# Moving gated attention's state chain into the projection's block, and state-space activations to their projection

**Profiler page.** How to read it: one execution, slowest core, us unless ns; L and a number is a source line. 1 busy time by engine, 2 the same in 40 slices (tenths; PEclk the granted TensorE clock), 3 DMA queues, 4 the chain that set the end, 5 groups by cost and what they waited for, 6 DMA issues and landing times. The chain is left out here.

```text
span 3619.4 us, 35011 instructions
## 1 busy us (share of the span) xinstructions
PE 3346.4 (92%) x12642; PEld 1891.8 (52%) x12642; DVE 1600.5 (44%) x2838; ACT 765.7 (21%) x1556; POOL 266.4 (7%) x372
## 2 busy tenths in 40 slices
PE   8995599999997899999999999698999998989998
PEld 3443247544474344444444444335544498868886
DVE  6882715893355111111111110556526288644553
ACT  1102312112113011010010010225544266120001
POOL 1000021000001000000000000100000187000000
PEclk9995699999998999999999999799999999999998
DMA  8860028212115999999999995413323101312220
GB/s 264 300 211 25 14 108 317 80 70 70 47 53 210 399 401 400 397 393 398 396 394 401 394 393 220 146 48 94 120 95 115 34 25 39 131 69 71 93 94 24
DMA packets 204253, 683.62 MB, mean 189 GB/s; under 512 B 15974, under 2 KB 27832, under 8 KB 171356
## 3 DMA queue, kind: packets, MB, share of 16 engines
q1 hardware_dynamic: 179340, 607.83, 44.7%
q0 software_dynamic: 14576, 48.71, 3.8%
q10 hardware_dynamic: 10208, 25.37, 1.9%
HBM read 628.63 MB, written 53.23 MB: 188 GB/s over the span
## 5 line engine op out<-in xcount | busy, mean ns | idle before, releaser
L2604 PE MATMUL bank<-moe_gu,all_hT 128*128 128x512 f32 x1024 | 445.2, 595 | 10.6 <-PEq L136 9.4
L2886 DVE TENSOR_SCALAR all_hT<-bank 128x512 f32<-128x512 f32 x48 | 33.2, 692 | 798.9 <-PE bank L2610 637.4
L2604 PEld LDWEIGHTS bank<-moe_gu,all_hT 128*128 128x128 f32 x1024 | 195.3, 191 | 256.2 <-issue 254.8
L2626 PE MATMUL bank<-moe_gu,all_hT 128*64 128x512 f32 x1024 | 222.6, 592 | 1.5 <-issue 1.5
L1922 PE MATMUL bank<-all_hT,early_w 128*128 128x512 f32 x512 | 220.2, 592 | 0.0
L2646 PE MATMUL bank<-moe_dn,moe_rows 128*128 128x512 f32 x480 | 210.0, 595 | 4.2 <-ACT moe_rows L2781 4.2
L1922 PEld LDWEIGHTS bank<-all_hT,early_w 128*128 128x128 f32 x512 | 97.3, 190 | 122.0 <-issue 122.0
L1984 DVE SCALAR_TENSOR_TENSOR b_conv<-conv_ya,all_table,b_conv 128x512 f32<-128x512 f32 x240 | 159.4, 748 | 0.0
L2626 PEld LDWEIGHTS bank<-moe_gu,all_hT 128*64 128x64 f32 x1024 | 76.4, 137 | 144.8 <-issue 144.8
L2646 PEld LDWEIGHTS bank<-moe_dn,moe_rows 128*128 128x128 f32 x480 | 90.0, 190 | 115.3 <-issue 107.6
L3956 PE MATMUL bank<-hg_qs,hg_ks 128*128 128x64 f32 x896 | 114.3, 279 | 19.7 <-ACT hg_ks L3845 13.8
(11 more groups left out here) (837 smaller groups left out, 5389.2 us busy)
## 6 DMA issues: line engine op xcount, KB each, us to landing
moe_gu<-in_w_gu_dram SPq DMA_DIRECT2D x128, 2048.0 KB, 14.6
moe_dn<-in_w_dn_dram SPq DMA_DIRECT2D x62, 2048.0 KB, 14.2
early_w<-in_w_in_dram SPq DMA_DIRECT2D x13, 2048.0 KB, 9.0
expert_rows<-b_z POOLq DMA_DIRECT2D x49, 512.0 KB, 20.5
mods_w<-in_w_mod_dram SPq DMA_DIRECT2D x48, 512.0 KB, 5.3
mods_w<-in_ada_w_dram SPq DMA_DIRECT2D x48, 512.0 KB, 5.1
late_w<-in_w_up_dram SPq DMA_DIRECT2D x8, 2048.0 KB, 9.0
late_w<-in_w_down_dram SPq DMA_DIRECT2D x8, 2048.0 KB, 7.8
```

Of the source, the lines that this page charges most:

```text
L2604: mm = nc.tensor.matmul(B[bank][:], xb2[:, k, :], gu[:, q, kk, col:col + HALF], start=(k == 0), stop=False)
L2626: mm = nc.tensor.matmul(B[bank][part, :], xb1[:, k % 4, k // 4, :], gu[:, 4 + q, kk, col + h * HALF:col + (h + 1) * HALF], start=(k == 0), ...
L2886: vec.tensor_scalar(g, gate[:], SWIGLU_LIMIT, None, ALU.min).then_inc(clipped, 1)
```

**Timings so far.**

| | before |
|---|---|
| median (range) of 2 runs | 3618.32 us (3616.84 to 3619.79) |
| profiled execution: its time / span | 3621.61 us / 3619.4 us |
| busy: PE, DVE, ACT | 3346.4 (92%), 1600.5 (44%), 765.7 us (21%) |
| mean DMA rate | 189 GB/s |
| a choice round on DVE, mean: MAX8, MATCH_REPLACE8, its value load | 636, 616, 92 ns |
| DVE SCALAR_TENSOR_TENSOR 48x2048 / 48x96 (states, x24) | 2284 ns / 5.47 us in all |
| ACT function 48x2048 / table load | 1909 / 1283 ns |
| ACT activation of a state-space tile, 128x512 | 7.45 us for 12 |

**Reference program.**

```python
def gla_mixer(q, k, v, glog):               # 4 heads, dk 48, dv 96, chunks of 64 tokens
    b = jnp.cumsum(gf, axis=2)              # gf: log_sigmoid(gz @ w2 + b2) / 16, by chunk
    qe = qf * jnp.exp(b) * (dk ** -0.5)
    ke = kf * jnp.exp(-b)
    kd = kf * jnp.exp(b[:, :, -1:] - b)
    A = jnp.where(tril, jnp.einsum('bnihd,bnjhd->bnhij', qe, ke), 0.0)
    o_intra = jnp.einsum('bnhij,bnjhv->bnihv', A, vf)
    U = jnp.einsum('bnjhd,bnjhv->bnhdv', kd, vf)
    # S[c] = exp(b_last)[c] * S[c-1] + U[c]  (scan over the 8 chunks)
    o_inter = jnp.einsum('bnihd,bnhdv->bnihv', qe, S_prev)
    return o_intra + o_inter                # then rmsnorm, times silu(gate)

def dsa_mixer(...):                         # per block of 128 queries
    score = jnp.where(key_pos <= query_pos, score, -inf)
    _, idx = lax.top_k(score, 128)          # attention is over these keys alone

def ssd_mixer(z, xbc, ...):                 # third block
    xbc = jax.nn.silu(depthwise_conv_centred(xbc, conv_w) + conv_b)   # 5 taps
    xm, bm, cm = jnp.split(xbc, ...)        # then y = xh * d_skip, scores = cc . bc, scans both ways
```

**Modification.** Heads 0, 1 and 2, 3 are laid at rows 0 and 64 of a tile, so that two heads share one instruction (112 rows). A class `GatedChain` holds the gated attention up to its states; its steps are called from the projection's streams after given tiles (TensorE, ScalarE) and weight groups (VectorE). A class `Choice` holds the index rounds; 34 of 48 stay in the projection, 14 run in the gated attention's block. `ssd_prepare` is gone: its transposes, copies and skip product lie in `ssd_inputs`, whose activations go between the copies. The raw tiles get 8 places in turn in place of 12.

```diff
+class GatedChain:                       # ROWS = 112, PAIRS = 2, banks 5 and 6
+    def gates(self, pe, evicted):       # w2 x gz, two heads into one bank
+    def bias(self, act, free, units): ...   # z = bank + bias, x2
+    def logs(self, act): ...            # Abs, Exp, Ln over [112, 2, 512]
+    def sums(self, dve):
+        dve.wait_ge(self.logged, 3)
+        # min(z, 0) - log; one scan per pair; kd = b_last - b per pair
+    def decays(self, act): ...          # three Exp over [112, 2, 512]
+    def weigh(self, dve):
+        dve.wait_ge(self.decayed, 3)
+        # kd *= k, q *= e, k *= z, each over [112, 2, 512]
+    def turn(self, pe): ...             # 8 transposes of 112 rows
+    def copy(self, dve): ...            # 2 copies of 128x448
+    def update(self, pe, i): ...        # 16 matmuls of 64 tokens a pair
+    def chain(self, dve, i):
+        dve.wait_ge(self.updates, i + 1)
+        # S[c] = e_last[c] * S[c-1] + U[c], 7 steps a pair, two heads in one
+
 def projection(...):
-    kinds ... [("pair", h) for h in range(GLA_H)]
+    kinds ... [("gq", 0), ("gq", 1), ("gk", 0), ("gk", 1)]
+    GATES_AFTER, DECAYS_AFTER, TURN_AFTER, UPDATE_AFTER = 10, 15, 19, (21, 25)
+    ROUNDS_HERE = choice.ROUNDS - TOPK // 8 + 2
+    SUMS_AFTER, WEIGH_AFTER, COPY_AFTER, CHAIN_AFTER = 11, 14, 16, (18, 21)
     # tensor, after tile n
+                if n == GATES_AFTER:
+                    pe.wait_ge(relued, U)
+                    chain.gates(pe, copied)
+                elif n == TURN_AFTER:
+                    chain.turn(pe)
+                elif n in UPDATE_AFTER:
+                    chain.update(pe, UPDATE_AFTER.index(n))
     # scalar, after tile n
+                if n == GATES_AFTER + 1:
+                    chain.bias(act, weighed, U)
+                    chain.logs(act)
+                elif n == DECAYS_AFTER:
+                    chain.decays(act)
     # vector
             for g in range(3 + U // 2, mods.count):
                 mods.accumulate(dve, g)
-                for _ in range(4):
-                    next(choice, None)
-            for _ in choice:
-                pass
+                if g == SUMS_AFTER:
+                    chain.sums(dve)
+                elif g == WEIGH_AFTER:
+                    chain.weigh(dve)
+                elif g == COPY_AFTER:
+                    chain.copy(dve)
+                elif g in CHAIN_AFTER:
+                    chain.chain(dve, CHAIN_AFTER.index(g))
+                choice.rounds(dve, (ROUNDS_HERE * (g - 2 - U // 2)) // (mods.count - 3 - U // 2))

 def gated_attention(...):
     # tensor: gates, turns and updates gone; scores first
     # vector: log-sigmoid, sums, weights, copies and states gone
             for h in range(GLA_H):
-                dve.wait_ge(pe_done, PE_U + 1 + h)
+                dve.wait_ge(scores, h + 1)
                 nc.vector.tensor_tensor(AT[:, h, :]..., mask..., ALU.mult)
+            choice.rounds(dve, choice.ROUNDS)
             for h in range(GLA_H):
                 # y[:, h] = out * rstd * norm_g * gate

 def ssd_inputs(...):
+    RAW = 8
-        (raw,) = bufs(nc, ctx, "si", raw=[P, XT, T + 2 * PAD])
+        (raw,) = bufs(nc, ctx, "si", raw=[P, RAW, T + 2 * PAD])
     # tensor, behind the 12 tiles
+            for i in range(len(outs)):      # 10 tiles transposed, 2 of scores
+                pe.wait_ge(activated, i + 1)
+                ...
     # scalar
             for n in range(TILES):
                 act.wait_ge(product, n + 1)
+                if n >= RAW:
+                    act.wait_ge(convolved, n - RAW + 1)
-                nc.scalar.copy(raw[:, n, PAD:PAD + T], B[n % 8][:])
+                nc.scalar.copy(raw[:, n % RAW, PAD:PAD + T], B[n % 8][:])
-            for n in range(XT):
-                act.wait_ge(convolved, n + 1)
-                nc.scalar.activation(xbc[:, n, :], xbc[:, n, :], ACT.Silu, ...)
+                if n >= 4:
+                    for m in range(4) if n == 4 else [n - 1]:
+                        activate(m)
+            for i in range(len(outs)):
+                if i == LAST_AFTER:         # 4
+                    activate(TILES - 1)
+                act.wait_ge(turned, i + 1)
+                nc.scalar.copy(outs[i], turn_bank(i)...)
     # vector, at its end
+            for k in range(KT):
+                dve.wait_ge(activated, k + 1)
+                nc.vector.tensor_scalar(y[:, k, :], xbc[:, k, :], skip[:, k:k + 1], None, ALU.mult)
-def ssd_prepare(core, xbc, x_tm, b_tm, scores, y, skip, ident):
```

More of the change, by code:

```diff
@@ L1088, with head_pair, __init__, load @@
 INDEX_UNITS = [(t, j) for t in range(1, TT) for j in range(IDX_H)]
-def projection(core, hT, to, opening, gain, pick, relu_places, mods):
+def head_pair(h):
+    lo = 64 * (h // 2)
+    return slice(lo, lo + GLA_DK), h % 2
+class GatedChain:
+    ROWS = 64 + GLA_DK
+    PAIRS = 2
+    CH = T // GLA_CHUNK
+    def __init__(self, core, ctx, to, gate_w2, gate_b, ident, scratch, aside, banks):
+        nc = core.nc
+        self.core, self.nc, self.ident, self.banks = core, nc, ident, banks
+        self.gate_w2, self.gate_b = gate_w2, gate_b
+        rows = slice(0, self.ROWS)
+        self.q, self.k = to["gq"][rows, 0:2, :], to["gk"][rows, 0:2, :]
+        self.e, self.kdT, self.gz, self.gv = to["e"][rows], to["kdT"], to["gz"], to["gv"]
+        self.z, self.log = scratch[rows, 0:2, :], scratch[rows, 2:4, :]
+        self.kd, self.reset = aside[rows, 0:2, :], aside[rows, 2, :]
+        self.w2, self.gb, self.S = bufs(nc, ctx, "gla", w2=[GLA_RANK, 192], gb=[self.ROWS, self.PAIRS],
+                                        S=[self.ROWS, self.PAIRS, self.CH - 1, GLA_DV])
+        (self.loaded, self.projected, self.biased, self.logged, self.summed, self.decayed, self.weighed, self.turned,
+         self.copied, self.updates, self.chained) = sems(nc, ctx, *(f"chain_{s}" for s in (
+             "loaded", "projected", "biased", "logged", "summed", "decayed", "weighed", "turned", "copied", "updates",
+             "chained")))
+    def load(self, sp):
+        sp.dma_start(self.w2[:], self.gate_w2).then_inc(self.loaded, 16)
+        sp.dma_start(self.reset, self.core.const("reset64", self.ROWS)).then_inc(self.loaded, 16)
+        flat = self.gate_b.rearrange("(r q) -> r q", q=1)
+        with self.nc.allow_non_contiguous_dma("a few columns"):
+            for i in range(self.PAIRS):
+                for lo, n in ((0, 64), (64, GLA_DK)):
+                    at = GLA_DK * (i + 2 * (lo // 64))
+                    sp.dma_start(self.gb[lo:lo + n, i:i + 1], flat[at:at + n, :]).then_inc(self.loaded, 16)
+    def gates(self, pe, evicted):
+        pe.wait_ge(self.loaded, 96)
+        pe.wait_ge(evicted, 2)
+        for i in range(self.PAIRS):
+            bank = self.core.bank[self.banks[i]]
+            self.nc.tensor.matmul(bank[0:64, :], self.w2[:, i * GLA_DK:i * GLA_DK + 64], self.gz[:], start=True, stop=True,
+                                  skip_group_check=True)
+            at = (i + 2) * GLA_DK
+            self.nc.tensor.matmul(bank[64:self.ROWS, :], self.w2[:, at:at + GLA_DK], self.gz[:], start=True, stop=True,
+                                  skip_group_check=True).then_inc(self.projected, 1)
+    def bias(self, act, free, units):
+        act.wait_ge(free, units)
+        act.wait_ge(self.loaded, 96)
+        for i in range(self.PAIRS):
+            act.wait_ge(self.projected, i + 1)
+            self.nc.scalar.activation(self.z[:, i, :], self.core.bank[self.banks[i]][0:self.ROWS, :], ACT.Identity,
+                                      bias=self.gb[:, i:i + 1]).then_inc(self.biased, 1)
+    def logs(self, act):
+        act.wait_ge(self.biased, 2)
+        self.nc.scalar.activation(self.log, self.z, ACT.Abs).then_inc(self.logged, 1)
+        act.wait_ge(self.logged, 1)
+        self.nc.scalar.activation(self.log, self.log, ACT.Exp, scale=-1.0).then_inc(self.logged, 1)
+        act.wait_ge(self.logged, 2)
+        self.nc.scalar.activation(self.log, self.log, ACT.Ln, bias=1.0).then_inc(self.logged, 1)
+    def sums(self, dve):
+        dve.wait_ge(self.logged, 3)
+        self.nc.vector.scalar_tensor_tensor(out=self.log, in0=self.z, scalar=0.0, in1=self.log, op0=ALU.min,
+                                            op1=ALU.subtract).then_inc(self.summed, 1)
+        dve.wait_ge(self.summed, 1)
+        dve.wait_ge(self.loaded, 96)
+        for i in range(self.PAIRS):
+            scan = self.nc.vector.tensor_tensor_scan(self.log[:, i, :], self.reset, self.log[:, i, :], 0.0, ALU.mult, ALU.add)
+        scan.then_inc(self.summed, 1)
+        dve.wait_ge(self.summed, 2)
+        by_chunk = lambda tiles: tiles.rearrange("p i (c t) -> p i c t", t=GLA_CHUNK)
+        for i in range(self.PAIRS):
+            b = by_chunk(self.log)[:, i]
+            kd = self.nc.vector.tensor_tensor(by_chunk(self.kd)[:, i],
+                                              b[:, :, GLA_CHUNK - 1:GLA_CHUNK].to_broadcast([self.ROWS, self.CH, GLA_CHUNK]),
```

(205 more changed lines are left out.)

142 lines of the change are left out of this document (25 added, 117 removed).

**Estimate beforehand.** The prediction took VectorE and TensorE, both nearly full, to bound the projection, with an exposed chain of hand-offs behind it. Sum: 3618.3 - 51 - 8.5 - 5 + 3 = 3557 us, 8 times in 10 between 3540 and 3573.

**After the run.** Run time went down by 1.8%.

| | before | after |
|---|---|---|
| median (range) of 2 runs | 3618.32 us (3616.84 to 3619.79) | 3553.41 us (3553.32 to 3553.50) |
| profiled execution: time / span | 3621.61 / 3619.4 us | 3553.50 / 3551.7 us |
| ratio | | 0.9824, 95% interval 0.9808 to 0.9840 |

The kernel is 64.9 us (1.8%) faster, within the range given and inside 2%.

The account below looks back on a forecast made before the run.

Parts of the forecast that it names:

- The chain's 51 us leave the path: Between projection and first score product: gates, decays, turns and states now lie inside the projection; main term, -51 us.
- The 14 choice rounds moved into the gated attention cost nothing in their new place: Gated attention: rounds of an estimated 19 us fit VectorE's 30.99 us idle before its first output product; no cost.
- Inside the projection both engines are full and wait for one another, +3 us: Projection: VectorE gives up 19 us, takes on some 13; TensorE takes on some 9; charged +3 us.
- TensorE keeps the higher clock for a part of scores and products, -5 us: Gated scores and products: without the gap, higher clock for part of TensorE's 34 us, -5 us; -17 if for all.
- The state-space inputs, -8.5 us: Last projection tile's copy to next stage: activations and most transposes move ahead, 12 of 20.5 us stay; -8.5 us.
- The forecast's way to a slower kernel: Projection: VectorE stands still for each chain step, 51 us return, rounds stay exposed some 19 us; about 3629 us.

**Why the prediction was right, and where a step of it missed.**

The time forecast was 3557 us, the time measured 3553.4; the main cause is the one forecast. 51 us between the projection and the scores, in which engines handed the gated chain (gates, decays, turned keys, states) to one another, have gone from the path: the scores began 51.6 us behind the projection and begin 0.65 us behind it now. With the chain called behind the boundary again, still in pairs, the kernel took 3581.8 us, 28 more, and the chain 38.5 us of its timeline. So the place, not the pairing, is the larger part; the pairing by itself saves 13 of the 51.6 us.

- **The chain's 51 us leave the path.** Right: 51.6 less 0.65 is 51.0.
- **The 14 choice rounds moved into the gated attention cost nothing in their new place.** Right: they end at 301.05 us, and VectorE is idle 9.3 us more before its first output product. From the first score to that product the changed kernel took 37.4 us, a kernel with the same block (only the state-space part undone) 36.4, and with all rounds back in the projection it took 36.3.
- **Inside the projection both engines are full and wait for one another, +3 us.** This step missed, in sign: the projection ends 2.7 us earlier. Two sizes lie behind it, and I netted them by eye. VectorE was the limit, so the rounds that left gave 10.8 us (kernel before with the rounds alone moved: projection's end at 264.3 against 275.1 us). The chain then costs 8.1 us against that kernel, and 9.4 us against the one with the chain called behind the boundary in pairs (272.4 against 264.3 and 262.9). The forecast put the chain's work on TensorE, the new limit, at 9 us, and that this is near the cost is luck: in the changed kernel the chain's groups on TensorE take 5.4 us (1.9 for the gates, whose two groups run at the same time, 1.0 for the turns, 2.5 for the updates). Groups from 60 to 300 us (line, engine, operation, tiles, shapes, count | busy us, mean ns | idle us before):

```profile
L1135 PE MATMUL bank<-b_gz,gla_w 16*64 16x512 f32 x4 | 1.9, 600 | 0.0
L1138 PE MATMUL bank<-b_gz,gla_w 16*48 16x512 f32 x4 | 1.9, 597 | 0.0
L1197 PE MATMUL bank<-all_ident,b_y_gla 112*128 112x112 f32 x8 | 1.0, 263 | 0.0
L1217 PE MATMUL bank<-b_gv,b_gk 64*64 64x96 f32 (+1 forms) x64 | 2.5, 248 | 0.0
```

Another 1.9 us is TensorE's one wait for VectorE's weight groups that is shown at the end of this part. Where the rest goes stays open; the changed kernel and the one with only the state-space part undone, the same up to here, end the projection 0.9 us apart (272.4 and 271.4), so a part of it may be no more than the spread of profiles. With the rounds left in the projection and the chain moved in, its end is at 284.0 us and the kernel takes 3566.0: then the chain costs 8.9 us with nothing to pay for it. VectorE's new work, about 14 us in the trace of the changed kernel, was not charged in full once VectorE had time to spare.

- **TensorE keeps the higher clock for a part of scores and products, -5 us.** Missed in size: from the first score to the first output product 38.9 us became 37.4. The scores ran at full clock, 3.47 us in place of 7.19. But the masks then waited until 277.0 us for loads issued only at 272.96 and 273.35, behind a weight load issued at 271.60, the products ran at 0.50 as before, and the sums of the norm behind them took 7.12 us in place of 6.38. That all scores ran at full clock is particular to this profile: with only the state-space part undone the same scores took 4.95 us, and with all rounds back in the projection 5.26. The masks began 3.9 to 4.0 us behind the first score in all three, so faster scores brought little: the products began 4.75, 4.88 and 5.19 us behind it. The clock falls without the gap of 1.28 us that the wait leaves on TensorE, too: in the profile of the kernel with only the state-space part undone it falls while the scores still run (272.07 to 277.02 us), to a mean of 0.72 over four us in which TensorE is busy 3.93. Windows of that kernel (us; busy us and count of PE, PEld, DVE, ACT, POOL; granted clock; DMA share; GB/s):

```profile
272.00:276.00 4.00, 3.93 (x29) 3.96 (x30) 0.00 (x0) 0.00 (x0) 0.10 (x1) 0.72 0.75 267
276.00:280.00 4.00, 4.00 (x17) 2.98 (x16) 3.93 (x8) 0.00 (x0) 0.00 (x0) 0.50 0.01 4
```

The Trainium skill (TensorE: Matmul & The Clock Gate, Part 1) says that the gate is set by how busy the engine has been recently, with 2.4 GHz for a busy one; by that the 22.7 us of products would have taken about half, an estimated 11 us less. The trace doesn't agree as far as busy is what the records show: 20 of 20 us from 280 to 300 us, at 0.50. What sets the clock for these small products was not tried.

- **The state-space inputs, -8.5 us.** Right, a little low: 20.5 us became 10.4, and with that part undone the kernel took 3564.6 us, 11.2 more.

By the timelines -51.0 - 2.7 - 1.6 - 10.1 is -65.4 us; the medians differ by -64.9. That the forecast came within 4 us is in part luck: the projection came out 5.7 us better than its term, the clock 3.4 us worse, the state-space inputs 1.6 us better.

The forecast's way to a slower kernel, VectorE standing still in the projection for each step of the chain, didn't come: the steps are spaced so that results are there, but for a little, when the next engine asks. In the changed kernel's waits (engine and tile, what it waited for: us, times, longest) VectorE waited for a step of the chain once for more than 0.5 us, 1.3 us for ScalarE's logarithm (20 to 275 us), and TensorE's matmuls waited for VectorE's weight groups once from 150 to 262 us, for 1.9 us.

```profile
DVE b_y_rest L1159 <- ACT b_y_rest L1155: 1.3, 1, 1.3
PE bank L620 <- DVE b_y_rest L614: 1.9, 1, 1.9
```

**What to carry to other kernels.**

A chain of short steps over several engines costs its full length when it stands between two stages, and far less when its steps are spread through the stage ahead: here 38.5 to 51.6 us against 8 to 9, of which 5.4 us are its work on the engine that limits there. So find the limiting engine first, and take work from it that has idle room elsewhere (here 14 choice rounds, worth 10.8 us in one stage and free in the next); name the engine that limits afterwards and charge first what is added there, not the sum over engines. A stage that now starts without a gap wants its small loads issued in the stage ahead: here the wait for them left TensorE idle for 1.28 us. Issuing them earlier was not tried.

**What the runs showed of the hardware that was not expected.**

In the changed kernel TensorE's granted clock fell from 1.00 (2.4 GHz) to 0.50 (1.2 GHz) and stayed there through the 23 us of gated products although TensorE's records fill 20 of 20 us from 280 to 300 us; it had been at 1.00 at the projection's end and through the scores up to 276 us, where they fill 3.35 of 4 us (272 to 276). So a busy share near 1 in a window doesn't tell its clock: read the clock column.

A switch of ScalarE's function tables shows as 1.28 us. In the kernel with the chain called behind the boundary in pairs the function before ended at 274.39, the load ran from 274.40 for 1.28 us, and the next function began at 275.70. The Trainium skill (ScalarE: Activation LUTs, What ACT_TABLE_LOAD costs) gives about 1283 ns for the load and 1380 ns more for a drain. This trace agrees on the load; no such drain is seen in it.
